# Local attention: values as TensorE's weights, two heads' probabilities moving, normalized ahead by GpSimd, the sink a column of the scores

### What is the reference?

```python
def window_gqa(q, k, v, sinks):
    ...
    scores = einsum("bnqhgd,bnkhd->bnhgqk", qb, kb) * HEAD_DIM ** -0.5
    scores = where(mask, scores, NEG)
    m = maximum(max(scores, axis=-1), s)          # s: the head's sink
    p = exp(scores - m)
    probs = p / (sum(p, axis=-1) + exp(s - m))
    out = einsum("bnhgqk,bnkhd->bnqhgd", probs, vb)
    return out.reshape(B, S, Q_W)
```

### What does the change do?

The weighing takes the values (128 keys by 64 features) as weights and moves the transposed probabilities of both heads of a pair, 256 columns, once for each key block and pair; its result is features by tokens already, so the transposition of the result and VectorE's scaling of it go. The division is made before the transposition instead: VectorE inverts the sum of a unit (`invert`), and GpSimd multiplies the unit's probabilities by it (`normalize`), which TensorE's transpose waits for. GpSimd also writes the sink into column 0 of the unit's scores (`sink`), so that one exponential with its sum covers scores and sink. The probabilities have three buffers in place of two, the transposed ones two for pairs. GpSimd's other work of this stretch, the high parts of the queries and the weights' splits, is put between the units' multiplications, the splits in four parts. ScalarE copies the result in two pieces of 64 partitions.

```diff
+        wprobs = sb("wprobs", [P, 3, 3 * P + 1], F32, R_AT + 30 * KB)
+        wprobsT = sb("wprobsT", [P, 2, 2, 3 * P], F32, R_AT + 24 * KB)
...
+        def normalized(v):
+            return v + 2 + min(v, 2 * NBLK * KT - 3)
...
-            for p in range(1, KT):
-                queries_high(p, 0)
-                if p < KT - 1:
-                    split(START["q"] + p + 2, (START["q"] + p + 2) // 2, p % 2, True)
-                queries_high(p, 1)
+            def window():
+                s, U = attns["aw"], 2 * NBLK * KT
+                def query_high(v, p, c, h):
+                    pool.wait_ge(q_rot, 2 * p + c + 1)
+                    pool.wait_ge(s["ot"], normalized(v) + 1)
...
+                    pool.tensor_copy(QS[p % 2][at, h, c * 512:(c + 1) * 512], rotating[at, :]).then_inc(q_hi, 1)
+                    pool.wait_ge(q_hi, 4 * p + 2 * c + h + 1)
+                def split_part(p, i):
...
+                def sink(v):
+                    return pool.tensor_scalar(wprobs[:, v % 3, 0:1], vcol("sinks", v // 16 * 2 + v % 2), 1 / SINK_SCALE, None,
+                                              ALU.mult)
+                def normalize(v):
+                    e = wprobs[:, v % 3, 1:width(v) + 1]
+                    pool.wait_ge(s["os"], v + 1)
+                    pool.tensor_scalar(e, e, wstat[:, 4, v % 8:v % 8 + 1], None, ALU.mult).then_inc(s["ot"], 1)
+                    if v + 3 < U:
+                        sink(v + 3).then_inc(s["ot"], 1)
...
+                for v in range(U):
+                    normalize(v)
+                    if v in sum_at:
+                        query_high(v, *sum_at[v], 0)
+                    if v - 1 in sum_at:
+                        query_high(v, *sum_at[v - 1], 1)
+                    if 1 <= v // 16 < KT - 1 and v % 16 in (1, 2, 5, 6):
+                        split_part(v // 16, (1, 2, 5, 6).index(v % 16))
... TensorE
                 def turn(v):
-                    pe.wait_ge(s["pr"], v + 1)
+                    pe.wait_ge(s["ot"], normalized(v))
...
-                def weigh(v):
...
-                        mm = pe.matmul(AUX[:, 3, h * HD:(h + 1) * HD], probsT[:, v % 2, t * P:(t + 1) * P],
-                                       vals[:, k0 + t, p // 2 * HD:(p // 2 + 1) * HD], start=(t == 0), stop=(k0 + t == k1 - 1))
-                def turn_result(n):
...
-                    pe.transpose(G[:, p % 2, 512:512 + P], O_sb[:, n % 2, :], ident).then_inc(s["ot"], 1)
+                def weigh(n):
                     p = n // NBLK
+                    pe.wait_ge(s["pc"], 2 * n + 2)
...
+                        mm = pe.matmul(AUX[0:HD, 3, 0:2 * P],
+                                       vals[:, k0 + t, p // 2 * HD:(p // 2 + 1) * HD],
+                                       wprobsT[:, n % 2, :, t * P:(t + 1) * P], start=(t == 0), stop=(k0 + t == k1 - 1))
...
                     turn(v)
-                    if v >= 3 and v % 2:
-                        turn_result((v - 3) // 2)
-                    if v:
-                        weigh(v - 1)
+                    if v and v % 2 == 0:
+                        weigh(v // 2 - 1)
... ScalarE
                 def exp(v):
-                    if v >= 2:
-                        act.wait_ge(s["pt"], v - 1)
...
+                    act.wait_ge(s["ot"], normalized(v - 3) + 1 if v >= 3 else 1)
                     wait_apart(act, s["mx"], v + 1)
-                    act.activation(wstat[:, 3, t], vcol("sinks", v // 16 * 2 + v % 2), ACT.Exp, bias=negm)
-                    e = probs[:, v % 2, 0:width(v)]
-                    act.activation(e, e, ACT.Exp, bias=negm, scale=SINK_SCALE, accum_out=wstat[:, 2, t])\
+                    e = wprobs[:, v % 3, 0:width(v) + 1]
+                    act.activation(e, e, ACT.Exp, bias=wstat[:, 1, t], scale=SINK_SCALE, accum_out=wstat[:, 2, t])\
                        .then_inc(s["pr"], 1)
...
-                    act.copy(mixed[:, p, b * P:(b + 1) * P], G[:, p % 2, 512:512 + P]).then_inc(s["oc"], 1)
+                    for h in range(2):
+                        copied = act.copy(mixed[h * HD:(h + 1) * HD, p, b * P:(b + 1) * P],
+                                          AUX[0:HD, 3, h * P:(h + 1) * P])
+                    copied.then_inc(s["oc"], 1)
... VectorE
                 def peak(v):
-                    if v >= 2:
-                        dve.wait_ge(s["pt"], v - 1)
+                    if v >= 3:
+                        dve.wait_ge(s["pt"], v - 2)
...
-                def scale_out(n):
...
+                def invert(v):
+                    t = slice(v % 8, v % 8 + 1)
+                    dve.wait_ge(s["pr"], v + 1)
+                    dve.reciprocal(wstat[:, 4, t], wstat[:, 2, t]).then_inc(s["os"], 1)
...
                     if v in sum_at:
                         rotate(*sum_at[v], made)
+                    invert(v)
                     if v + 2 < U:
                         peak(v + 2)
-                    if v and v % 2 == 0:
-                        scale_out(v // 2 - 1)
```

More of the change, by code:

```diff
@@ L1016, in _ @@
             splits(MEM_JOBS + 2, START["k"])
-            def queries_high(p, c):
-                pool.wait_ge(q_rot, 2 * p + c + 1)
-                for h in range(2):
+            splits(START["k"], START["q"] + 2)
+            split(START["q"] + 2, START["q"] // 2 + 1, 0, True)
+            def window():
[3 more added lines that the diff above has]
+                    pool.wait_ge(s["ot"], normalized(v) + 1)
                     at = slice(h * HD, (h + 1) * HD)
@@ L1024, in queries_high @@
                     pool.wait_ge(q_hi, 4 * p + 2 * c + h + 1)
-            splits(START["k"], START["q"] + 2)
-            split(START["q"] + 2, START["q"] // 2 + 1, 0, True)
-            for p in range(1, KT):
-                queries_high(p, 0)
-                if p < KT - 1:
-                    split(START["q"] + p + 2, (START["q"] + p + 2) // 2, p % 2, True)
-                queries_high(p, 1)
+                def split_part(p, i):
+                    n, par = START["q"] + p + 2, p % 2
+                    ks = slice(i % 2 * KT // 2, (i % 2 + 1) * KT // 2)
+                    if i == 0:
+                        pool.wait_ge(w_loaded[par], n // 2 * 16 + 16)
+                        wait_apart(pool, job_done, n - 1)
+                    elif i == 2:
+                        pool.wait_ge(w_hi, n + 1)
+                    if i < 2:
+                        ins = pool.tensor_copy(whi[:, par, ks], wraw[:, par, ks])
+                    else:
+                        ins = pool.tensor_tensor(wlo[:, par, ks], wraw[:, par, ks], whi[:, par, ks], ALU.subtract)
+                    if i % 2:
+                        ins.then_inc(w_hi if i == 1 else w_split, 1)
+                def sink(v):
[7 more added lines that the diff above has]
+                        sink(v + 3).then_inc(s["ot"], 1)
+                pool.wait_ge(const_in, 16)
+                sink(0)
+                sink(1)
+                sink(2).then_inc(s["ot"], 1)
+                for v in range(U):
[6 more added lines that the diff above has]
+                        split_part(v // 16, (1, 2, 5, 6).index(v % 16))
+            window()
             def split_mixed(l, k, made, value):
@@ L1507, in query_part @@
                             pe.wait_ge(s["pr"], (p - 1) * 2 * NBLK)
-                    if c == 1 and k == 0 and p >= 2:
-                        pe.wait_ge(s["oc"], (p - 1) * NBLK)
                     cols = slice(c * 512, (c + 1) * 512)
@@ L1563, in turn @@
                     for t in range(k1 - k0):
-                        tr = pe.transpose(AUX[:, 2, t * P:(t + 1) * P], probs[:, v % 2, t * P:(t + 1) * P], ident)
+                        tr = pe.transpose(AUX[:, 2, t * P:(t + 1) * P], wprobs[:, v % 3, 1 + t * P:1 + (t + 1) * P], ident)
                     tr.then_inc(s["pt"], 1)
-                def weigh(v):
[L1568 to L1573, removed]
-                        mm = pe.matmul(AUX[:, 3, h * HD:(h + 1) * HD], probsT[:, v % 2, t * P:(t + 1) * P],
-                                       vals[:, k0 + t, p // 2 * HD:(p // 2 + 1) * HD], start=(t == 0), stop=(k0 + t == k1 - 1))
-                    mm.then_inc(s["pv"], 1)
-                def turn_result(n):
+                def weigh(n):
                     p = n // NBLK
-                    pe.wait_ge(s["os"], n + 1)
+                    pe.wait_ge(s["pc"], 2 * n + 2)
                     if n:
                         pe.wait_ge(s["oc"], n)
-                    if n % NBLK == 0:
-                        pe.wait_ge(evac["act"], 3 + BASE["q"]["act"] + p)
-                    pe.transpose(G[:, p % 2, 512:512 + P], O_sb[:, n % 2, :], ident).then_inc(s["ot"], 1)
+                    k0, k1 = key_blocks(2 * n)
+                    for t in range(k1 - k0):
+                        mm = pe.matmul(AUX[0:HD, 3, 0:2 * P],
+                                       vals[:, k0 + t, p // 2 * HD:(p // 2 + 1) * HD],
```

(43 more changed lines are left out.)

### What did one profiled run look like?

The page is one execution under the profiler, slowest core; times in us unless marked ns, Lnnn a source line. Parts: engine busy times, 40 slices in busy tenths (PEclk is TensorE's granted clock), DMA queues, the critical chain, the costliest instruction groups (busy, mean ns, idle before and its releaser), DMA issues.

```text
span 3344.7 us, 43234 instructions
## 1 busy us (share of the span) xinstructions
PE 3261.7 (98%) x15426; PEld 2680.3 (80%) x15426; DVE 2045.7 (61%) x2598; ACT 1517.6 (45%) x2700; POOL 1524.1 (46%) x1073
## 2 busy tenths in 40 slices
PE   8999999999999999999999999999999999989999
PEld 7778888888888887777888888887788888757887
DVE  6666761854444487785285444448868768755455
ACT  6446660544444445764144444444555455324011
POOL 1121114467777740024346777774744434434250
PEclk9999999999999999999999999999999999999999
DMA  5010013334444449921232232334355555535241
GB/s 219 20 45 17 18 41 97 142 121 156 151 168 173 175 152 217 200 60 51 93 134 101 101 111 103 119 114 157 126 180 180 169 182 192 173 108 213 94 151 63
DMA packets 128574, 425.56 MB, mean 127 GB/s; under 512 B 12384, under 2 KB 16992, under 8 KB 111232
## 3 DMA queue, kind: packets, MB, share of 16 engines
q1 hardware_dynamic: 109248, 319.73, 28.4%
q0 software_dynamic: 6992, 54.53, 6.0%
q10 hardware_dynamic: 12144, 48.83, 4.0%
HBM read 382.93 MB, written 93.32 MB: 142 GB/s over the span
## 4 chain that ended last, share of the span: by engine, by line
PE 80%; DVE 7%; ACT 5%; issue 4%; POOL 2%; DMA 1%; ACTq 0%; SPq 0%; DVEq 0%; POOLq 0%
PE G L1273 21%; PE G L2013 12%; PE AUX L1680 12%; PE G L1743 10%; PE G L1767 4%; PE G L2074 3%; PE G L1512 2%; PE AUX L1574 2%; PE AUX L1905 2%; PE AUX L1793 2%; POOL slot_lo L1045 1%; PE AUX L1641 1%; PE AUX L1564 1%; PE AUX L2036 1%; PE G L1395 1%
## 5 line engine op out<-in xcount | busy, mean ns | idle before, releaser
L1200 POOL TENSOR_TENSOR cell_lo<-pair_raw,cell_hi 128x512 fp32r<-128x512 f32 x182 | 291.6, 1604 | 387.2 <-ACT cell_hi L2874 386.8
L996 POOL CAST whi<-wraw 128x1024 fp32r<-128x1024 f32 (+1 forms) x69 | 69.8, 1011 | 577.6 <-PE G L1273 238.3
L1273 PE MATMUL G<-Hhi,whi 128*128 128x512 f32 x720 | 295.7, 411 | 5.5 <-DVE Hlo L3439 2.8
L1273 PE MATMUL G<-Hhi,wlo 128*128 128x512 f32 x720 | 282.0, 392 | 0.0
L1273 PE MATMUL G<-Hlo,whi 128*128 128x512 f32 x720 | 282.0, 392 | 0.0
L1045 POOL TENSOR_TENSOR slot_lo<-raw_even,slot_hi 128x512 fp32r<-128x512 f32 x156 | 207.7, 1333 | 114.7 <-ACT slot_hi L2460 113.1
L1045 POOL TENSOR_TENSOR slot_lo<-raw_odd,slot_hi 128x512 fp32r<-128x512 f32 x156 | 204.9, 1318 | 102.6 <-ACT slot_hi L2460 102.6
L3663 DVE TENSOR_TENSOR X<-G,X 128x1024 f32<-128x1024 f32 x120 | 146.7, 1223 | 142.4 <-PE G L1743 142.4
L2013 PE MATMUL G<-Hhi,cell_hi 128*128 128x512 f32 x520 | 214.1, 412 | 8.9 <-POOL cell_lo L1200 4.0
L2013 PE MATMUL G<-Hhi,cell_lo 128*128 128x512 f32 x520 | 204.1, 393 | 0.0
L2013 PE MATMUL G<-Hlo,cell_hi 128*128 128x512 f32 x520 | 203.9, 392 | 0.0
(11 more groups left out here) (606 smaller groups left out, 9525.4 us busy)
## 6 DMA issues: line engine op xcount, KB each, us to landing
wraw<-wjobs SPq DMA_DIRECT2D x96, 512.0 KB, 3.6
b_hi<-operand_tiles SPq DMA_DIRECT2D x60, 512.0 KB, 6.4
b_lo<-operand_tiles SPq DMA_DIRECT2D x60, 512.0 KB, 7.1
sum_blocks<-pair_blocks POOLq DMA_DIRECT2D x13, 2048.0 KB, 10.1
pair_raw<-sum_blocks SPq DMA_DIRECT2D x104, 256.0 KB, 2.7
Hhi<-operand_tiles SPq DMA_DIRECT2D x52, 512.0 KB, 6.6
Hlo<-operand_tiles SPq DMA_DIRECT2D x52, 512.0 KB, 8.5
pair_raw<-pair_blocks SPq DMA_DIRECT2D x78, 256.0 KB, 3.9
```

The source lines that it names most:

```text
L1200: pool.tensor_tensor(cell_lo[n % 3][:], pair_raw[n % 8][:], cell_hi[n % 3][:], ALU.subtract).then_inc(m_lo, 1)
L1273: mm = pe.matmul(G[:, par if psum is None else psum, cols], w[:, par, k, :], x[:, k, cols], start=(i == 0 and j == 0), stop=(i == kt - 1 a ...
```

### How fast was the old version?

| what | before |
|---|---|
| median of 3 runs | 3346.4 us (3345.65 to 3347.64) |
| the profiled execution: its own time | 3346.47 us |
| the profiled execution: span of the trace | 3344.7 us |
| TensorE matmul busy, whole span | 3261.7 us (98%) |
| VectorE, ScalarE, GpSimd busy, whole span | 2045.7 (61%), 1517.6 (45%), 1524.1 us (46%) |
| TensorE busy from 262 to 445 us (183 us of the units) | 181.3 us |
| TensorE busy from 220 to 262 us and from 445 to 489 us | 36.8 of 42 us and 37.8 of 44 us |
| VectorE, ScalarE, GpSimd busy from 220 to 489 us | 191.3, 183.5, 44.9 us of 269 |

### What happened to the run time?

New time over old: 1.0248, so slower.

The changed kernel takes 3430.2 us (3425.97 to 3432.92) against 3346.1 us: 84 us slower, ratio 1.0248 with a 95% interval of 1.0235 to 1.0262. The prediction was 3339.5 us, with a range of 3331 to 3350.

A forecast was written before the change was run, and what follows sets the result against it. TensorE was taken to bound the kernel: 3346.4 us, less 9.5 from its shorter queue, plus 3 for new stalls, gave about 3340, put at 3339.5 us, with a range of 3331 to 3350.

The forecast's parts named there:

- the loop: Transposes, copy, exponential, inversion, multiplication, transposes: 2.8 us with hops for two units, against 4.1 us of TensorE's pieces, so no new stalls there.
- the multiplication: GpSimd's product between inversion and transposes: about 0.56 us for 384 columns, priced by the cast's 742 ns for 512.
- The prediction's own rival: GpSimd multiplies at its subtraction's price, 0.9 us; casts and splits delay transposes: about 3356 us; chance of slower 0.20.
- TensorE's shorter queue: Over all units, TensorE's queue gets about 9.5 us shorter: turned results gone, weighing slightly longer.
- 64 turned results: TensorE's transposed result of each pair goes: 64 at 0.18 us, 11.5 us in all.
- 0.03 us a pair for the weighing: On TensorE, a pair of three key blocks takes 1.27 us instead of 1.24: 2 us more in all.
- The 1 us set aside for a late split after the last unit: After the last unit, GpSimd splits the next weights late, costing about 1 us.
- the 0.21 us reckoned for a pass: In TensorE's weighing, each pass adds 0.21 us, six adding 1.27 us a pair.

### Why was the prediction wrong?

**The main cause.** The change put the softmax's division between the exponential and the transposes, with its factor made in VectorE's queue and its product on GpSimd; TensorE then waited for it. With the division left out and all else of the change in place the kernel took 3341.4 us against the change's 3430.2 us: the division as placed there costs 89 us. All else of the change, in a kernel that divides nowhere, is worth about 5 us against the kernel before (ratio 0.9985, 0.9975 to 0.9995). Some 10 us of the loss, as an estimate, came by way of TensorE's granted clock, which was 0.80 and 0.73 near the two ends of the units, where TensorE waited, and 1.00 there without the division.

**The step that failed first: the loop.** The prediction reckoned one loop, transposes, copy, exponential, inversion, multiplication, transposes, at 2.8 us for two units, and found it shorter than TensorE's pieces. It left out VectorE's queue. The inversion of a unit stands behind the mask and maximum of the next one there (only 26 of 126 inversions waited for their own exponential); those wait for scores; and TensorE issues these scores behind the transposes and the weighing of earlier units. This loop took 5.01 us for two units in the trace, against 4.28 us of TensorE's pieces before. Where query parts are cast, a second loop through the cast, VectorE's subtraction and the inversion behind it took 3.40 us for one unit. As an estimate, 28 units with such casts at 3.40 - 2.14 = 1.26 us more, and 50 pairs of the others at 5.01 - 4.28 = 0.73 us more, are 35 + 37 = 72 of the 84 us. Measured from exponential to exponential, a head pair of 16 units in the filled stretch took 43.1 us in place of 33.0, and 33.3 without the division. Cutting the inversion out of both loops, with the multiplications left on GpSimd, gave 52 us back (3378.0 us).

**The term that was mis-sized: the multiplication.** Priced by a cast at 0.56 us for 384 columns, it took 1.27 us. The prediction's own rival had 0.9 us for it and 3356 us for the kernel; the mechanism of that rival, transposes held up by multiplications, casts and splits, is a part of what happened, at a larger size. With only 128 columns of each unit multiplied (0.63 us) 45 us came back (3385.3 us), and with the multiplication on VectorE (0.46 us) 58 us (3372.4 us). Price and place share the loss and overlap: neither repair alone returned it all.

**TensorE's shorter queue did not come.** The prediction took 9.5 us off TensorE: 64 turned results of 0.18 us, less 0.03 us a pair for the weighing. The turned results did go. But a pair's pieces, with the division left out and TensorE busy without a gap, took 4.36 us, not 4.28 - 0.15 = 4.13: the weighing took 1.44 us where 1.27 was reckoned, and the scores behind it 0.54 where scores behind transposes took 0.34. The trace of that kernel shows both at the change between weights of 128 columns and of 64, described below. The turned result was mis-sized too: by the distances between starts it had added 0.11 us where nothing held it up, 7 us in all and not 11.5, and a pair took 4.20 us before and 4.39 after. So in the filled stretch TensorE's queue grew longer, and the 5 us that remain came from the first and last units, where TensorE had gaps before; which part of the change gave them was not separated. That 3341.4 us without the division lies in the predicted range is chance. The 1 us set aside for a late split after the last unit was no new cost: that piece is 0.91 us in both kernels.

**One repair that did not work.** Issuing the weighing one unit later, to take its 1.44 us out of the first loop, was expected to give about 90 us and gave 13 (3417.1 us): the second loop does not pass through the weighing and stood as before, at 3.39 us for a unit. With the inversion cut as well it cost 9 us (3386.7 us against 3378.0); GpSimd's instructions added up to 7 us more there, and what lengthened them is open.

### What carries over to other kernels?

Before work is put between two steps of a pipelined chain, walk every in-order queue that it joins and ask what stands ahead of it there: a small operation (an inversion of 0.16 us) behind a neighbour that waits for another engine closes a loop that no sum of the chain's own durations shows. Price an operation on an engine by a row of that very operation; a cast on GpSimd was no guide to a multiplication by a factor of each partition. A division left until after the products, as the kernel before had it, kept TensorE waiting far less here: its transposition waited 4.6 us in all for the scaled results, the changed kernel's transposes 65.2 us for the multiplications.

### What did the runs show of the hardware?

**GpSimd's multiplication by a factor of each partition.** It took 627, 945 and 1265 ns for 128, 256 and 384 f32 columns, which is 2.5 ns a column and 0.3 us fixed; a cast of 64 partitions by 512 columns took GpSimd 605 ns in the changed kernel. VectorE took 355 and 460 ns for the multiplication of 256 and 384 columns, 0.8 ns a column. The Trainium skill (GPSIMD Engine Reference, 4.1 Engine selection) calls one-input operations there "roughly line-rate"; this case's rows do not agree with that, and the measurement decides.

**GpSimd beside VectorE.** In the kernel without the inversion the same multiplication took 1.76 us where a VectorE subtraction of two SBUF tiles had begun 0.06 us ahead of it, against 1.26 us without one (timeline of that kernel):

```profile
336.24 0.69 DVE L3318 TENSOR_TENSOR QS<-rotating,QS 64x512 fp32r<-64x512 f32 x1 [0.49 <-POOL QS L1038]
336.30 1.76 POOL L1066 TENSOR_SCALAR wprobs<-wprobs,wstat 128x384 f32<-128x384 f32 x1
```

The Trainium skill (GPSIMD Engine Reference, 1. Specifications) says that GpSimd shares its SBUF interfaces with VectorE, with contention from VectorE instructions of two SBUF inputs. These rows agree, with 0.5 us lost to a subtraction of 0.69 us; other rows agree in part only. Of the 27 multiplications of 384 columns in that kernel that overlapped such a subtraction by more than 0.25 us, the 18 that began behind it took 1.47 to 1.80 us. The 9 that began ahead of it took 1.26 or 1.27 us, and there the subtraction took longer, 0.70 to 0.97 us. In the changed kernel a VectorE product of two SBUF tiles ran whole inside nine multiplications, and neither took longer than alone, as here:

```profile
353.52 1.26 POOL L1066 TENSOR_SCALAR wprobs<-wprobs,wstat 128x384 f32<-128x384 f32 x1 [1.20 <-DVE wstat L3351]
...
354.05 0.68 DVE L3307 TENSOR_TENSOR T<-partners,sin 128x512 f32<-128x512 f32 x1
```

So which of the two began first matters here, and two SBUF inputs alone do not decide it; what does was not tried.

**Weights of 64 columns among weights of 128.** In the kernel without the division the weight loads did not run ahead at the change of width. The weighing's first load starts with its product, and so does the load of the scores behind it (timeline, weight loads and products):

```profile
327.42 1.05 PEld L1621 LDWEIGHTS AUX<-wprobsT,vals 128*64 128x64 f32 x6 [0.17 <-issue]
327.42 1.51 PE L1621 MATMUL AUX<-wprobsT,vals 128*64 128x256 f32 x6
328.86 0.19 PEld L1601 LDWEIGHTS AUX<-keys_hi,QS 128*128 128x128 f32 x1 [0.39 <-ACT wprobs L2399]
328.86 0.44 PE L1601 MATMUL AUX<-keys_hi,QS 128*128 128x384 f32 x1
```

The load's bracket names ScalarE's exponential, but that is not what it waited for: in all 37 weighings from 262 to 420 us the scores start 0.31 us behind the last pass, whether the profile names it or nothing. The weighing's first pass starts 0.20 us behind the last transpose, and from the second on its passes start 0.22 us apart, close to the 0.21 us reckoned for a pass.

In the kernel before, with weights of 128 columns throughout, these two distances were 0.08 and 0.11 us, and the scores' load at the same place starts 0.03 us ahead of its product, while the weighing still runs:

```profile
440.00 0.79 PE L1574 MATMUL AUX<-vals,probsT 128*128 128x64 f32 x6
...
440.57 0.19 PEld L1554 LDWEIGHTS AUX<-keys_hi,QS 128*128 128x128 f32 x1
440.60 0.42 PE L1554 MATMUL AUX<-keys_hi,QS 128*128 128x384 f32 x1
```

That the width is the cause was not tried; a weighing with 128 columns of weights would tell.
